# Two matmuls for 644 columns: 322 + 322, or 512 + 132

## The chip, the core and the metric

The kernel runs on one core of one Trainium2 chip. The metric is the device time of one launch in microseconds; lower is better. Before the change it is 2844.88 us, the median of 2 runs (2843.41 to 2846.34).

## What is computed

One step of a trunk of two layers over 128 prompt tokens and 512 latent tokens, width 1024, float32. In short:

```python
def trunk_layer(x, mod, lp, row, col, ctx):
    sh1, sc1, g1, sh2, sc2, g2 = jnp.split(mod[:, None, :], 6, axis=-1)
    h = rmsnorm(x, lp['pre_mix_g']) * (1.0 + sc1) + sh1
    mix, c_kv, k_pe = token_mixing(h, lp, row, col, ctx)
    x = x + g1 * rmsnorm(mix, lp['post_mix_g'])
    h = rmsnorm(x, lp['pre_ffn_g']) * (1.0 + sc2) + sh2
    x = x + g2 * rmsnorm(conv_ffn(h, lp), lp['post_ffn_g'])
    return x, c_kv, k_pe
```

`mod` is silu(c) @ ada_w + ada_b, a vector per group of tokens. `token_mixing` projects h with w_in, runs four branches on parts of it (attention, a convolution module, a gated token MLP, pooling), projects each branch, sums them with sigmoid gates that are taken from h as well, and multiplies by w_out. `conv_ffn` is silu(gate) * value of a 3-tap convolution of h @ ffn_up, then @ ffn_down.

## The kernel before

**Layout.** Features lie on the 128 partitions, tokens along the free dimension. The tokens of both groups stand in one line of TOK = 644 columns: 128 prompt tokens, 2 columns of zeros, 512 latent tokens, 2 columns of zeros. A product writes a tile of 128 output features x 644 columns.

**PSUM sets.** PSUM (`ps`, 8 banks of 512 float32 columns) is used as 4 sets of 2 banks. A tile takes a set: columns 0 to 321 in the first bank, 322 to 643 in the second (HALF = 322). `halves(s)` (L258) is the view of both, and `two` (L270) splits the line in SBUF to match. Semaphores `set_full[s]` and `set_empty[s]` pass a set between TensorE and its reader.

**Precision.** Weights and activations are each split into a high and a low part of type float32r, and a product is the three matmuls hi x hi, lo x hi, hi x lo (L493 to L496). Each goes once per half, so a k-step of a tile is 6 matmuls of 322 columns. For each matmul the profile shows a weight load (LDWEIGHTS, engine PEld) of its own. Products of plain float32 type, in attention and the small sums, appear as two matmuls each.

**The stages of a layer,** with the pairs of halves in each:
- p1: 16 tiles of the input projection, K = 1024 (384 pairs). The first four go k by k through all sets (`first_group`, L502), the rest tile by tile (`product`, L482).
- attention, whose matmuls the change leaves alone, but for the pooling product at L747.
- merge: for each of 8 blocks d of output features, 4 gate tiles from h and 4 branch tiles, 42 k-steps in all (1008 pairs), in the order of MERGE_PLAN. VectorE multiplies and sums the branches.
- out: 8 tiles (192 pairs). up: 44 tiles (1056 pairs), first group and then 10 iterations of 4 tiles. down: 44 k-steps of 4 tiles (528 pairs; `down_chunk`, L821).

**Who feeds TensorE.** SyncE loads weight blocks of 128 x 512 into a ring of 4 slots, GpSimd splits them (L435, L437). ScalarE and VectorE make the high and low parts of the activations, copy the tiles out of PSUM and do the convolutions.

**The ada sums.** The vectors `mod` of later stages are summed in between. ScalarE starts the load of a 128 x 1024 tile (`load_ada`), VectorE multiplies it by the conditioning vector and sums it to 128 x 128 per group (L1246, L1248: 16 instructions for a tile), and TensorE sums over partitions with matmuls of one column (`ada`, L522). They write into spare columns behind the 322 of the first bank of a set, before that set's tile is computed; ScalarE reads them with `keep_ada` (L908). In an up iteration TensorE waits for two such sums ahead of tile 3 (set 3); ScalarE starts their successors' loads when that tile is full; VectorE does them at the head of its next iteration, after the convolutions of tiles 2 and 3. In merge there is one ahead of each gate tile but the first.

All of this order is written out by hand, with each engine's program in its own block.

Of the kernel before, what the change touches and what calls it, by code (L numbers as in the profile page):

```python
# [25 lines left out]
ACT = mybir.ActivationFunctionType  # L26
# [6 lines left out]
SEQ, DEC_SEQ, PAST = 128, 512, 128  # L33
# [20 lines left out]

SAMPLE0 = SEQ + 2
TOK = SAMPLE0 + DEC_SEQ + 2
HALF = TOK // 2
REGIONS = ((0, SEQ, 0), (SAMPLE0, DEC_SEQ, 1))
NBLK = 5
BLOCK_COL = [0] + [SAMPLE0 + P * b for b in range(4)]  # L60
# [78 lines left out]
EDGE = 8  # L139
# [7 lines left out]
def trunk_kernel(nc, x_in, cond_in, w_ada, w_lin, w_merge, w_pair, params_in, tables_in, ctx_ckv, ctx_kpe, const_in,  # L147
                 y_out, ckv_out, kpe_out):
    with ExitStack() as ctx:
# [18 lines left out]
        ones = const[:, P:2 * P]  # L168
# [40 lines left out]
        pool_x = u("pool_x", 8088, PPAD)  # L209
# [9 lines left out]
        br = u("br", A_END, 10 * TOK, shape=[10, TOK])  # L219
# [29 lines left out]
        ada_part = u("ada_part", E0 + 3872 + ADA_SLOTS * D_MODEL, ADA_PARTS * 2 * P, shape=[ADA_PARTS, 2, P])  # L249
# [3 lines left out]
        ps = ctx.enter_context(nc.psum_tensor("ps", [P, 8, 512], F32))  # L253

        def pset(s):
            return ps[:, 2 * s:2 * s + 2, :]

        def halves(s, lo=0, hi=P):  # L258

            return ps[lo:hi, 2 * s:2 * s + 2, 0:HALF]  # L260

        def line(s, n, lo=0, hi=P):

            return pset(s).rearrange("p a b -> p (a b)")[lo:hi, 0:n]
# [3 lines left out]
            return ps[lo:hi, 2 * s + g, 0:(SEQ, DEC_SEQ)[g]]  # L268

        def two(ap):  # L270
            return ap.rearrange("p (a b) -> p a b", a=2)

        def sem(name):
            return ctx.enter_context(nc.semaphore(name))
# [17 lines left out]
        mod_ready = sem("mod_ready")  # L292
# [182 lines left out]
        def _(pe):  # L475
# [4 lines left out]
            def product(L, phase, r, s, blocks, rhs, k_wait=None):  # L480


                total = sum(n for _, _, n in blocks)
                k = 0
                for b, (slot, nth, n) in enumerate(blocks):

                    pe.wait_ge(w_split[slot], ring_round(L, phase, nth + 1) + r)
                    for t in range(n):
                        if k_wait is not None:
                            k_wait(k)  # L490
                        hi, lo = rhs(k)
                        whi, wlo = w_hi[:, slot, t * P:(t + 1) * P], w_lo[:, slot, t * P:(t + 1) * P]
                        for i, (w, a) in enumerate(((whi, hi), (whi, lo), (wlo, hi))):  # L493
                            for j in range(2):
                                last = pe.matmul(ps[:, 2 * s + j, 0:HALF], w, a[:, j * HALF:(j + 1) * HALF],  # L495
                                                 start=(k == 0 and i == 0), stop=(k == total - 1 and i == 2))  # L496
                        k += 1
                    last.then_inc(set_full[s] if b == len(blocks) - 1 else w_used[slot], 1)
# [4 lines left out]
            def first_group(L, phase, rhs, k_wait):  # L503


                for k in range(DC):

                    pe.wait_ge(w_split[k % SLOTS], ring_round(L, phase, k // SLOTS + 1))
                    k_wait(k)
                    hi, lo = rhs(k)  # L510
                    for s in range(4):
                        whi, wlo = w_hi[:, k % SLOTS, s * P:(s + 1) * P], w_lo[:, k % SLOTS, s * P:(s + 1) * P]
                        for i, (w, a) in enumerate(((whi, hi), (whi, lo), (wlo, hi))):
                            for j in range(2):
                                last = pe.matmul(ps[:, 2 * s + j, 0:HALF], w, a[:, j * HALF:(j + 1) * HALF],  # L515
                                                 start=(k == 0 and i == 0), stop=(k == DC - 1 and i == 2))
                        if k == DC - 1:
                            last.then_inc(set_full[s], 1)
                    if k < DC - 1:
                        last.then_inc(w_used[k % SLOTS], 1)  # L520

            def ada(n, part, s, at=0):  # L522

                pe.wait_ge(ada_summed, n)
                for g in range(2):
                    pe.matmul(ps[:, 2 * s, HALF + at + g:HALF + at + g + 1], ada_part[:, part, g, :], ones[:, 0:1], start=True, stop=True)  # L526

            def two_blocks(j):

# [43 lines left out]
            for i in range(ADA_LOADS):  # L573
                pe.wait_ge(ada_pre_loaded[i], 16)
                for t in pre_tiles(i)[0]:
                    for k in range(DC):
                        last = pe.matmul(ps[:, 0, 2 * t:2 * t + 2], ada_pre[:, t, k * P:(k + 1) * P], cond[:, k, :],
                                         start=(k == 0), stop=(k == DC - 1))

            for i in range(ADA_LOADS):  # L580
                for t in pre_tiles(i)[1]:
                    n = t // 2
                    pe.wait_ge(ada_pre_summed, n + 1)
                    for g in range(2):
                        last = pe.matmul(ps[:, 0, 2 * t + g:2 * t + g + 1], ada_pre_part[:, n, g, :], ones[:, 0:1], start=True, stop=True)
            last.then_inc(set_full[0], 1)
            with pe.Fori(0, DEPTH) as L:
# [31 lines left out]
                for b in range(NBLK):  # L619
                    s, bank = (0, b // 2) if b < 4 else (1, 0)  # L620
# [3 lines left out]
                    for c in range(2):  # L624
                        last = pe.transpose(ps[:, 2 * s + bank, (b % 2) * 256 + c * P:(b % 2) * 256 + (c + 1) * P],
                                            br[:, c, BLOCK_COL[b]:BLOCK_COL[b] + P], ident)
# [7 lines left out]
                for c in range(2):  # L634
                    begin(L, "p1", c, uses[c])
                    uses[c] += 1
                    for b in range(NBLK):
                        for g in range(2):
                            out = ps[64 * g:64 * g + 64, 2 * c + min(b, 1), max(b - 1, 0) * P:max(b - 1, 0) * P + P]
                            last = pe.matmul(out, tok_major[:, b, c * P + 64 * g:c * P + 64 * g + 64],  # L640
                                             ws_t[:, (2 * c + g) * P:(2 * c + g + 1) * P], start=True, stop=True)
# [100 lines left out]
                for c in range(2):  # L742
                    begin(L, "expand", 2 + c, 0)
                    pe.wait_ge(pool_ready, L * 2 + (c + 1))
                    w = tables[:, 768 + c * P:768 + (c + 1) * P]
                    for j in range(2):
                        last = pe.matmul(ps[:, 2 * (2 + c) + j, 0:HALF], w, br[:, 8 + c, j * HALF:(j + 1) * HALF], start=True, stop=True)  # L747
                    last.then_inc(set_full[2 + c], 1)
                with pe.Fori(0, N_PAIRS - 1) as p:
                    pair(p, lambda s, k: set_use(L, "pair", s, k) + p * PAIR_USES[s], True)  # L750
# [17 lines left out]
                for c in range(2):  # L768
                    begin(L, "lnback", 2 + c, 0)
                    for b in range(NBLK):  # L770
                        last = pe.transpose(ps[:, 2 * (2 + c) + min(b, 1), max(b - 1, 0) * P:max(b - 1, 0) * P + P],
                                            conv_tok[:, b, c * P:(c + 1) * P], ident)
# [3 lines left out]
                with pe.Fori(0, DC) as d:  # L776
                    b0 = gate = 0
                    for s, half, branch in MERGE_PLAN:
# [9 lines left out]
                        else:  # L788
                            first, n = BRANCH_CHUNKS[branch]
# [34 lines left out]
                def down_chunk(pass_, chunk, nth, slot, par_, start, stop):  # L824

                    pe.wait_ge(w_split[slot], ring_round(L, "down", 1) + nth)
                    pe.wait_ge(a_ready, L * (2 * FFC) + chunk + 1)
                    for s in range(4):
                        if start:
                            begin(L, "down", s, pass_)  # L830
                            if pass_ == 1 and s < 2:
                                ada(L * (2 * ADA) + (2 * ADA - 1 + s), s, s)
                        hi, lo = a_hi[:, par_, :], a_lo[:, par_, :]
                        whi, wlo = w_hi[:, slot, s * P:(s + 1) * P], w_lo[:, slot, s * P:(s + 1) * P]
                        for i, (w, a) in enumerate(((whi, hi), (whi, lo), (wlo, hi))):
                            for j in range(2):
                                last = pe.matmul(ps[:, 2 * s + j, 0:HALF], w, a[:, j * HALF:(j + 1) * HALF],  # L837
                                                 start=(start and i == 0), stop=(stop and i == 2))
                        if stop:
                            last.then_inc(set_full[s], 1)  # L840
                    if not stop:
                        last.then_inc(w_used[slot], 1)

                for q in range(2):
                    c0 = q * FFC
# [12 lines left out]
        def _(ac):  # L858
# [48 lines left out]

            def keep_ada(s, dst, at=0):  # L908

                ac.activation(dst, ps[:, 2 * s, HALF + at:HALF + at + 2], ACT.Copy).then_inc(mod_ready, 1)  # L910

            def column(t, k):
                return t[:, bass.ds(k, 1), :].rearrange("p a b -> p (a b)")
# [12 lines left out]
            with ac.Fori(0, DEPTH) as L:  # L926
# [15 lines left out]
                for t in range(QC + KVC):  # L942
                    s = tile_done(t)
# [24 lines left out]
                for c in range(2):  # L968

                    s = tile_done(10 + 3 * c)  # L970
                    ac.activation(two(br[:, 2 + c, :]), halves(s), ACT.Tanh, scale=0.5).then_inc(set_empty[s], 1)
                    s = tile_done(11 + 3 * c)
                    ac.activation(two(br[:, 4 + c, :]), halves(s), ACT.Copy).then_inc(set_empty[s], 1)
                    copied(s)

                    s = tile_done(12 + 3 * c)
                    ac.wait_ge(pool_x_free, L * 3 + (c + 1))
                    p0, in_first = 2 * EDGE + SEQ, HALF - SAMPLE0
                    ac.activation(pool_x[:, EDGE:EDGE + SEQ], ps[:, 2 * s, 0:SEQ], ACT.Copy)
                    ac.activation(pool_x[:, p0:p0 + in_first], ps[:, 2 * s, SAMPLE0:HALF], ACT.Copy)  # L980
                    ac.activation(pool_x[:, p0 + in_first:p0 + DEC_SEQ], ps[:, 2 * s + 1, 0:DEC_SEQ - in_first], ACT.Copy)\
                        .then_inc(set_empty[s], 1)
                    copied(s)
                assert uses == [4, 4, 6, 6], uses
# [891 lines left out]
```

## Time and profile before

| what | value |
|---|---|
| median of the runs | 2844.88 us |
| span of the profiled execution | 2841.1 us |
| TensorE busy with matmuls | 2507.0 us, 88% |
| weight loads busy | 2325.1 us, 82% |
| VectorE | 1879.8 us, 66% |
| GpSimd | 1292.9 us, 46% |
| ScalarE | 542.6 us, 19% |
| mean granted TensorE clock | 0.930 |

The profiled execution has no time of its own beside its span, which goes from the first to the last instruction. Times in the rows are microseconds from the start of the span. A granted clock of 1.00 is the 2.4 GHz level of TensorE, 0.50 the 1.2 GHz level. A matmul's duration includes its way through the array, so neighbours overlap: the pace is read from starts, or from a count of matmuls over a stretch.

### The profile page before, as it was taken

Reading aid. Unit: us, or ns where it says so; the run is one execution under the profiler, and the core shown is the slowest. Engines: PE = TensorE matmul, PEld = TensorE weight load, DVE = VectorE, ACT = ScalarE, POOL = GpSimd, SP = SyncE. Lnnn points to the kernel's source line nnn. Section 1 sums busy time; section 2 is a strip of 40 time slices with the busy share of each in tenths; the row PEclk is TensorE's granted clock in tenths of the full one; section 3 lists DMA queues with packets and bytes.
Section 4 is the critical chain, followed back from the end, with each engine's and each line's share of the span. In section 5 each row is a group of like instructions: output and inputs, shape, how many; then the busy total and the mean of one; then the engine's idle time right before and its main releaser. Section 6 shows DMA issues by size and latency. Waiting matters only on the chain.

```text
span 2841.1 us, 46397 instructions
## 1 busy us (share of the span) xinstructions
PE 2507.0 (88%) x15092; PEld 2325.1 (82%) x15092; DVE 1879.8 (66%) x3376; ACT 542.6 (19%) x977; POOL 1292.9 (46%) x1232
## 2 busy tenths in 40 slices
PE   6897889999977889989969888899999789999896
PEld 6894458999977888889969644699999688888896
DVE  5458757667457777776463886666673577777665
ACT  0203431110022111112221144311011211111221
POOL 1458204555524444445525751155554244444452
PEclk9998999999978999999969999899999699999998
DMA  5210102333311222222202001133332122222221
GB/s 193 63 51 12 46 16 87 105 113 105 102 53 49 89 89 89 89 82 67 70 27 86 31 10 37 46 106 112 109 108 82 34 75 89 88 86 88 78 67 56
DMA packets 101499, 211.85 MB, mean 75 GB/s; under 512 B 11232, under 2 KB 18848, under 8 KB 101408
## 3 DMA queue, kind: packets, MB, share of 16 engines
q1 hardware_dynamic: 84832, 151.66, 18.3%
q10 hardware_dynamic: 16576, 59.02, 6.1%
q8 instruction: 51, 0.84, 0.1%
q14 instruction: 40, 0.33, 0.0%
HBM read 207.71 MB, written 2.93 MB: 74 GB/s over the span
## 4 chain that ended last, share of the span: by engine, by line
PE 52%; DVE 24%; DVEq 12%; issue 5%; ACT 4%; ACTq 1%
PE ps L495 23%; DVE ada_part L1248 11%; PE ps L837 9%; PE ps L515 6%; DVEq L1253 5%; PE ps L712 3%; DVEq L1671 3%; PE ps L563 2%; PE ps L526 2%; DVE ada_part L1246 2%; DVEq L1677 1%; PE ps L658 1%; DVE macc L1618 1%; PE ps L701 1%; DVE mtmp L1614 1%
## 5 line engine op out<-in xcount | busy, mean ns | idle before, releaser
L435 POOL TENSOR_SCALAR w_hi<-w_raw 128x512 fp32r<-128x512 f32 x552 | 366.5, 664 | 1335.6 <-PE ps L495 364.8
L437 POOL TENSOR_TENSOR w_lo<-w_raw,w_hi 128x512 fp32r<-128x512 f32 x552 | 753.5, 1365 | 81.4 <-issue 1.1
L495 PE MATMUL ps<-h_hi,w_hi 128*128 128x322 f32 x2688 | 646.1, 322 | 0.0
L495 PE MATMUL ps<-h_lo,w_hi 128*128 128x322 f32 x2688 | 637.4, 319 | 0.0
L495 PE MATMUL ps<-h_hi,w_lo 128*128 128x322 f32 x2688 | 632.2, 317 | 0.0
L1248 DVE SCALAR_TENSOR_TENSOR ada_part<-ada_raw,cond,ada_part 128x128 f32<-128x128 f32 x1344 | 531.5, 445 | 38.9
L495 PEld LDWEIGHTS ps<-h_lo,w_hi 128*128 128x128 f32 x2688 | 472.6, 196 | 0.0
L495 PEld LDWEIGHTS ps<-h_hi,w_lo 128*128 128x128 f32 x2688 | 470.7, 196 | 0.0
L495 PEld LDWEIGHTS ps<-h_hi,w_hi 128*128 128x128 f32 x2688 | 469.2, 196 | 1.3 <-issue 1.3
L1691 DVE TENSOR_TENSOR a_lo<-act,a_hi 128x644 fp32r<-128x644 f32 x88 | 127.8, 1454 | 140.7 <-ACT a_hi L1166 139.6
L1674 DVE SCALAR_TENSOR_TENSOR up_y<-up_x,par,up_y 128x644 f32<-128x644 f32 x176 | 176.5, 1043 | 14.7 <-issue 13.6
L837 PE MATMUL ps<-a_hi,w_hi 128*128 128x322 f32 x704 | 164.9, 316 | 15.7 <-DVE a_lo L1691 15.7
L526 PEld LDWEIGHTS ps<-const,ada_part 128*128 128x128 f32 x384 | 59.9, 224 | 134.2 <-DVE ada_part L1248 134.1
L526 PE MATMUL ps<-const,ada_part 128*128 128x1 f32 x384 | 63.2, 274 | 119.8 <-DVE ada_part L1248 118.9
L837 PE MATMUL ps<-a_lo,w_hi 128*128 128x322 f32 x704 | 164.0, 314 | 0.0
L837 PE MATMUL ps<-a_hi,w_lo 128*128 128x322 f32 x704 | 163.9, 314 | 0.0
L837 PEld LDWEIGHTS ps<-a_hi,w_hi 128*128 128x128 f32 x704 | 120.3, 193 | 18.1 <-DVE a_lo L1691 17.8
L1614 DVE SCALAR_TENSOR_TENSOR mtmp<-gate_t,ps 128x644 f32<-128x644 f32 x48 | 39.4, 822 | 141.4 <-PE ps L495 141.4
L910 ACT ACTIVATE mod<-ps 128x2 f32 (+1 forms) x96 | 16.5, 172 | 609.3 <-PE ps L495 592.9
L1669 DVE TENSOR_SCALAR up_y<-up_x,par 128x644 f32<-128x644 f32 x88 | 58.4, 705 | 104.2 <-ACT up_x L1148 104.2
L1155 ACT ACTIVATE up_t<-up_y 128x644 f32<-128x644 f32 x44 | 32.7, 743 | 466.6 <-DVE up_y L1674 466.6
L837 PEld LDWEIGHTS ps<-a_lo,w_hi 128*128 128x128 f32 x704 | 120.6, 192 | 0.0
(200 smaller groups left out, 3666.2 us busy)
## 6 DMA issues: line engine op xcount, KB each, us to landing
w_raw<-in_w_lin_dram SPq DMA_DIRECT2D x360, 256.0 KB, 2.6
ada_raw<-in_w_ada_dram ACTq DMA_DIRECT2D x96, 512.0 KB, 3.8
w_raw<-in_w_merge_dram SPq DMA_DIRECT2D x144, 256.0 KB, 2.7
ada_pre<-in_w_ada_dram ACTq DMA_DIRECT2D x4, 2048.0 KB, 23.3
w_raw<-in_w_merge_dram SPq DMA_DIRECT2D x48, 128.0 KB, 2.0
pw<-in_w_pair_dram SPq DMA_DIRECT2D x8, 640.0 KB, 3.9
x<-in_x_dram SPq DMA_DIRECT2D x8, 322.0 KB, 7.1
out_y_dram<-x SPq DMA_DIRECT2D x8, 322.0 KB, 2.3
```

Of the source, the lines that this page charges most:

```text
L435: pool.tensor_scalar(w_hi[:, s, 0:n * P], raw, 1.0, 0.0, ALU.mult, ALU.add)
L437: pool.tensor_tensor(w_lo[:, s, 0:n * P], raw, w_hi[:, s, 0:n * P], ALU.subtract).then_inc(w_split[s], 1)
L495: last = pe.matmul(ps[:, 2 * s + j, 0:HALF], w, a[:, j * HALF:(j + 1) * HALF], start=(k == 0 and i == 0), stop=(k == total - 1 and i == 2))
L515: last = pe.matmul(ps[:, 2 * s + j, 0:HALF], w, a[:, j * HALF:(j + 1) * HALF], start=(k == 0 and i == 0), stop=(k == DC - 1 and i == 2))
L526: pe.matmul(ps[:, 2 * s, HALF + at + g:HALF + at + g + 1], ada_part[:, part, g, :], ones[:, 0:1], start=True, stop=True)
L712: pe.matmul(ps[0:V_HEAD, 7, :], v_pair[:, b, vs], probs_t[:, b, :], start=(b == 0), stop=(b == 4))
L837: last = pe.matmul(ps[:, 2 * s + j, 0:HALF], w, a[:, j * HALF:(j + 1) * HALF], start=(start and i == 0), stop=(stop and i == 2))
L1248: last = dv.scalar_tensor_tensor(out=acc[:, g, :], in0=w[:, k * P:(k + 1) * P], scalar=cond[:, k, g:g + 1], in1=acc[:, g, :], op0=ALU.mult ...
L1253: dv.drain()
L1671: dv.drain()
L1674: last = dv.scalar_tensor_tensor(out=up_y[:, j, :], in0=up_x[:, j, 1 + tap:1 + tap + TOK], scalar=col("ffn_dw", v, tap), in1=up_y[:, j, :] ...
L1691: dv.tensor_tensor(a_lo[:, n % 2, :], src, a_hi[:, n % 2, :], ALU.subtract).then_inc(a_ready, 1)
```

## The change

A tile's 644 columns go to its set as 512 (a full bank) and 132 instead of 322 and 322. The set's content becomes one unbroken line, so `halves` is the first 644 columns of the two banks and `two` does nothing. The ada columns move behind the 132 of the second bank. The copy for pooling reads the 512 latent columns in one instruction instead of two.

```diff
-HALF = TOK // 2
+BANK = 512
+REST = TOK - BANK
+PARTS = ((0, BANK), (BANK, REST))
...
         def halves(s, lo=0, hi=P):
-            return ps[lo:hi, 2 * s:2 * s + 2, 0:HALF]
+            return line(s, TOK, lo, hi)
...
         def two(ap):
-            return ap.rearrange("p (a b) -> p a b", a=2)
+            return ap
...
                         for i, (w, a) in enumerate(((whi, hi), (whi, lo), (wlo, hi))):
-                            for j in range(2):
-                                last = pe.matmul(ps[:, 2 * s + j, 0:HALF], w, a[:, j * HALF:(j + 1) * HALF],
+                            for j, (c0, width) in enumerate(PARTS):
+                                last = pe.matmul(ps[:, 2 * s + j, 0:width], w, a[:, c0:c0 + width],
                                                  start=(k == 0 and i == 0), stop=(k == total - 1 and i == 2))
...
-                    pe.matmul(ps[:, 2 * s, HALF + at + g:HALF + at + g + 1], ada_part[:, part, g, :], ones[:, 0:1], start=True, stop=True)
+                    pe.matmul(ps[:, 2 * s + 1, REST + at + g:REST + at + g + 1], ada_part[:, part, g, :], ones[:, 0:1], start=True, stop=True)
...
-                ac.activation(dst, ps[:, 2 * s, HALF + at:HALF + at + 2], ACT.Copy).then_inc(mod_ready, 1)
+                ac.activation(dst, ps[:, 2 * s + 1, REST + at:REST + at + 2], ACT.Copy).then_inc(mod_ready, 1)
...
-                    p0, in_first = 2 * EDGE + SEQ, HALF - SAMPLE0
+                    p0 = 2 * EDGE + SEQ
                     ac.activation(pool_x[:, EDGE:EDGE + SEQ], ps[:, 2 * s, 0:SEQ], ACT.Copy)
-                    ac.activation(pool_x[:, p0:p0 + in_first], ps[:, 2 * s, SAMPLE0:HALF], ACT.Copy)
-                    ac.activation(pool_x[:, p0 + in_first:p0 + DEC_SEQ], ps[:, 2 * s + 1, 0:DEC_SEQ - in_first], ACT.Copy)\
+                    ac.activation(pool_x[:, p0:p0 + DEC_SEQ], pset(s).rearrange("p a b -> p (a b)")[:, SAMPLE0:SAMPLE0 + DEC_SEQ], ACT.Copy)\
                         .then_inc(set_empty[s], 1)
```

The loop over the halves is changed in the same way in `first_group`, `down_chunk` and the pooling product. Lines behind the head of the file are two later in the changed kernel (L495 becomes L497), behind the pooling copy one.

TensorE's order ahead of tile 3 of an up iteration, before (the two sums of L526, then the tile's k-steps; ISA rows are waits):

```order
L817 ISA
L524 ISA
L526 MATMUL ps<-const,ada_part 128x1 x2
L524 ISA
L526 MATMUL ps<-const,ada_part 128x1 x2
L495 MATMUL ps<-h_hi,w_hi 128x322 x2
L495 MATMUL ps<-h_lo,w_hi 128x322 x2
L495 MATMUL ps<-h_hi,w_lo 128x322 x2
```

The same place in the changed kernel:

```order
L819 ISA
L526 ISA
L528 MATMUL ps<-const,ada_part 128x1 x2
L526 ISA
L528 MATMUL ps<-const,ada_part 128x1 x2
L497 MATMUL ps<-h_hi,w_hi 128x512
L497 MATMUL ps<-h_hi,w_hi 128x132
L497 MATMUL ps<-h_lo,w_hi 128x512
L497 MATMUL ps<-h_lo,w_hi 128x132
L497 MATMUL ps<-h_hi,w_lo 128x512
L497 MATMUL ps<-h_hi,w_lo 128x132
```

Nothing is moved: the same number of matmuls stands in the same places, and two equal ones have become a wide and a narrow one.

## Rows read from the trace of the kernel before

**Rows 1.** The page: busy times, and TensorE's busy tenths and granted clock in 40 slices

```profile
PE 2507.0 (88%) x15092; PEld 2325.1 (82%) x15092; DVE 1879.8 (66%) x3376; ACT 542.6 (19%) x977; POOL 1292.9 (46%) x1232
...
PEclk9998999999978999999969999899999699999998
```

**Rows 2.** Groups by line (busy us, mean ns, idle before), then TensorE's waits (us, times, longest)

```profile
L495 PE MATMUL ps<-h_hi,w_hi 128*128 128x322 f32 x2688 | 646.1, 322 | 0.0
L837 PE MATMUL ps<-a_hi,w_hi 128*128 128x322 f32 x704 | 164.9, 316 | 15.7 <-DVE a_lo L1691 15.7
...
PE ps L526 <- DVE ada_part L1248: 118.9, 42, 8.4
```

**Rows 3.** Windows: us, busy and count of PE, PEld, DVE, ACT, POOL, then PEclk, DMA share, GB/s

```profile
118.26:146.86 28.60, 28.60 (x194) 28.60 (x193) 10.36 (x10) 6.92 (x10) 16.14 (x16) 1.00 0.26 74
223.11:225.79 2.68, 2.68 (x26) 2.68 (x24) 2.18 (x6) 0.80 (x1) 2.36 (x3) 1.00 0.01 3
...
562.95:603.22 40.27, 39.31 (x264) 38.78 (x264) 27.72 (x56) 4.32 (x8) 21.65 (x24) 1.00 0.36 108
...
954.46:1241.78 287.32, 257.03 (x1602) 254.88 (x1601) 227.44 (x386) 34.65 (x64) 139.67 (x128) 0.93 0.28 88
995.18:1000.90 5.72, 5.72 (x22) 5.72 (x23) 4.39 (x7) 1.34 (x2) 1.45 (x2) 0.50 0.00 0
```

**Rows 4.** L675, L712 and the end of a run of L495: ns min/median/max; L712's timeline

```profile
L675 PE MATMUL ps<-pw,ckv x192: 272/275/377, 223.1 to 1762.9; 128*128 128x128 f32 x192
...
L712 PE MATMUL ps<-probs_t,v_pair x160: 592/592/1116, 262.4 to 1801.8; 128*64 128x512 f32 x160
...
L495 PE MATMUL ps<-h_hi,w_lo x2: 308/311/314, 989.3 to 989.4; 128*128 128x322 f32 x2
...
267.75 1.45 PE L712 MATMUL ps<-probs_t,v_pair 128*64 128x512 f32 x3
269.04 0.38 PE L713 MATMUL ps<-probs_tp,v_pair 128*64 128x128 f32 x2
```

**Rows 5.** Timeline of the weight loads behind an ada sum in merge (start us, us)

```profile
562.95 0.52 PEld L526 LDWEIGHTS ps<-const,ada_part 128*128 128x128 f32 x4 [0.34 <-DVE ada_part L1248]
563.39 0.30 PEld L495 LDWEIGHTS ps<-h_hi,w_hi 128*128 128x128 f32 x2
563.65 0.34 PEld L495 LDWEIGHTS ps<-h_lo,w_hi 128*128 128x128 f32 x2
```

**Rows 6.** Timeline in merge: TensorE at the third ada of a d, VectorE's sum

```profile
581.45 0.46 PE L495 MATMUL ps<-br_hi,w_lo 128*128 128x322 f32 x2
582.80 0.61 PE L526 MATMUL ps<-const,ada_part 128*128 128x1 f32 x4 [0.89 <-DVE ada_part L1248]
...
576.31 6.43 DVE L1248 SCALAR_TENSOR_TENSOR ada_part<-ada_raw,cond,ada_part 128x128 f32<-128x128 f32 x14
```

**Rows 7.** Timeline in up: TensorE around two ada waits, VectorE's sums ahead of the second

```profile
1026.14 0.46 PE L495 MATMUL ps<-h_hi,w_lo 128*128 128x322 f32 x2
1030.16 1.13 PE L526 MATMUL ps<-const,ada_part 128*128 128x1 f32 x8 [3.56 <-DVE ada_part L1248]
...
1039.62 0.46 PE L495 MATMUL ps<-h_hi,w_lo 128*128 128x322 f32 x2
...
1061.10 0.46 PE L495 MATMUL ps<-h_hi,w_lo 128*128 128x322 f32 x2
1065.58 1.73 PE L526 MATMUL ps<-const,ada_part 128*128 128x1 f32 x8 [4.02 <-DVE ada_part L1248]
...
1054.87 11.18 DVE L1248 SCALAR_TENSOR_TENSOR ada_part<-ada_raw,cond,ada_part 128x128 f32<-128x128 f32 x28
```

**Rows 8.** Timeline: TensorE behind the long waits of p1, out and down

```profile
197.30 0.77 PE L640 MATMUL ps<-ws_t,tok_major 128*64 128x128 f32 x10 [1.84 <-DVEq L1474]
...
801.48 0.60 PE L526 MATMUL ps<-const,ada_part 128*128 128x1 f32 x4 [3.56 <-DVE ada_part L1248]
...
1266.94 0.75 PE L837 MATMUL ps<-a_hi,w_hi 128*128 128x322 f32 x2 [4.34 <-DVE a_lo L1691]
```

More of the change, by code:

```diff
@@ L513, in first_group @@
                         for i, (w, a) in enumerate(((whi, hi), (whi, lo), (wlo, hi))):
-                            for j in range(2):
-                                last = pe.matmul(ps[:, 2 * s + j, 0:HALF], w, a[:, j * HALF:(j + 1) * HALF],
+                            for j, (c0, width) in enumerate(PARTS):
+                                last = pe.matmul(ps[:, 2 * s + j, 0:width], w, a[:, c0:c0 + width],
                                                  start=(k == 0 and i == 0), stop=(k == DC - 1 and i == 2))
@@ L745, in _ @@
                     w = tables[:, 768 + c * P:768 + (c + 1) * P]
-                    for j in range(2):
-                        last = pe.matmul(ps[:, 2 * (2 + c) + j, 0:HALF], w, br[:, 8 + c, j * HALF:(j + 1) * HALF], start=True, stop=True)
+                    for j, (c0, n) in enumerate(PARTS):
+                        last = pe.matmul(ps[:, 2 * (2 + c) + j, 0:n], w, br[:, 8 + c, c0:c0 + n], start=True, stop=True)
                     last.then_inc(set_full[2 + c], 1)
@@ L835, in down_chunk @@
                         for i, (w, a) in enumerate(((whi, hi), (whi, lo), (wlo, hi))):
-                            for j in range(2):
-                                last = pe.matmul(ps[:, 2 * s + j, 0:HALF], w, a[:, j * HALF:(j + 1) * HALF],
+                            for j, (c0, width) in enumerate(PARTS):
+                                last = pe.matmul(ps[:, 2 * s + j, 0:width], w, a[:, c0:c0 + width],
                                                  start=(start and i == 0), stop=(stop and i == 2))
```

## The prediction

> **What bounds the kernel now.** I read the page first. TensorE is busy for 2507 of the 2841.1 us span at an almost full clock [rows 1], so its pace is the first question. The groups by line come next: nearly all its matmuls are the 322-column ones, 8064 of them in the three h groups of L495 alone, and the one large wait is at L526, where TensorE waits 118.9 us for VectorE's ada_part [rows 2]. The code has 3168 pairs of halves in a layer: p1 384, merge 1008, out 192, up 1056, down 528. That is 6336 in two layers, 12,672 matmuls.
>
> Then the pace, from stretches without a wait. In 118.26 to 146.86, 192 such matmuls take 28.60 us: 0.149 us each, 0.298 a pair [rows 3]. At 2.4 GHz 322 columns would be 0.134, so 0.015 more passes than a column a cycle needs. Under the 1.2 GHz level, 22 starts take 5.72 us (0.260 to 0.268 each), about the 0.268 of 322 cycles: there nothing is added [rows 3].
>
> Last, where TensorE doesn't set the pace. In up VectorE's ada sums come 3.6 to 4.0 us late in each iteration; in merge about 1 us, once per d [rows 6, 7].
>
> **The change part by part.** The sum is made against the profiled execution, span 2841.1 us; the median of the runs, 2844.88, lies 3.8 above it, and I add the difference to that median.
>
> The instructions and the columns stay the same: 12,672 matmuls, each with its own weight load, now 512 and 132 wide by turns. So all depends on what a matmul costs as a function of its width.
>
> *The narrow one.* A weight load can't be shorter than its own time. In L675, 128-column f32 matmuls, 24 take 223.11 to 225.79 = 2.68 us, 0.112 each [rows 3]. That these loads also limit the fp32r kind is seen where a run of one-column matmuls ends: two L495 loads together take 0.30 us instead of the usual 0.34, so the second starts 0.11 after the first (0.30 less the 0.19 of one load), against 0.15 in a row of 322s [rows 5]. So 0.11 is the floor of an fp32r load too. A narrow matmul streams for only 132/322 x 0.146 = 0.060 us. While it streams the load for the next wide one runs, and that load can't have begun before: in a row of 322s each load starts as the matmul before it starts, none is two ahead. Interval after a narrow start: 0.112. Nothing in this trace is a 132-column fp32r matmul, so the upper bound is that of the nearest fp32r rows, 0.149, which no fp32r pair undercuts; it would mean that two such neighbours carry a cost of their own beside the load.
>
> The Trainium skill's page "TensorE: Matmul & The Clock Gate", section "LDWEIGHTS (loading the stationary operand)", gives columns / 1.2 in ns, 107 for 128. By that rule the narrow one would be 0.107 to 0.110; the trace agrees, with 0.112.
>
> *The wide one.* Durations give the time of the stream. Between f32 matmuls of 128 and 512 columns the medians go from 275 to 592 ns [rows 4]: 0.826 ns for a column, two cycles, and 0.167 left over. Three of 512 in a row take 267.75 to 269.04, 0.430 each: 0.427 and 0.003 [rows 4]. The fp32r one lasts 311 ns; less 0.167 that is 0.144 to 0.146 for 322 columns, not 0.134. So the stream itself is slow by a tenth. It isn't the load beside it that takes the time: the last matmul before the wait at 989.4, with no load behind it, is among those of 308 to 314 [rows 4]. Three prices then: the excess is per column (512 x 0.453 = 0.232, with 0.003: 0.235); fixed (0.213 + 0.015 = 0.228); or gone (0.216, as the f32 rows have it). An excess that is hidden at 1.2 GHz, where a column takes twice as long, looks like a limit on columns per time, so I take 0.235.
>
> A pair: 0.235 + 0.112 = 0.347 instead of 0.298, 0.049 more. Ends: 0.216 + 0.112 = 0.328 (+0.030), and 0.235 + 0.149 = 0.384 (+0.086).
>
> *What of it lies on the path,* one layer:
> - p1: 384 x 0.049 = 18.8. The wait before L640 (1.84 idle [rows 8]) takes in most of tiles 12 and 13, 48 pairs: -1.8. Sum 17.0.
> - merge: 1008 x 0.049 = 49.4. A d takes 40.27 [rows 3]: 252 x 0.149 = 37.5, 12 one-column matmuls at 0.112 = 1.3, and 1.4 of waits. 1.05 of it is at the third ada, 581.75 to 582.80, behind a VectorE chain that ends with its sum at 582.74 and began with the branch tile 60 matmuls earlier [rows 6]. Those 30 pairs are 1.5 later, so this wait goes, and most of the rest: -1.3 x 8. Sum 39.0.
> - out: 192 x 0.049 = 9.4. The wait before tile 2's ada, 3.56 idle [rows 8], takes in 72 pairs, -3.5; with the wait gone the clock need not fall behind it, about 3.4 us at half speed, -1.7. Sum 4.2.
> - up: first group and the first wait's part, 120 pairs, 5.9. Then 9 iterations, now 287.32/8 = 35.9 each [rows 3]. The loop is closed over VectorE: tile 3 is full, ScalarE loads the next ada tiles, VectorE does its convolutions and both sums, TensorE gets the sum. From the last start of tile 3 (1039.76) to the next ada (1065.58) is 25.8, after the shorter cold stretches 25.4 [rows 7]. Tiles 0 to 2 are beside this: 21.5 now, 72 x 0.347 = 25.0 then, still inside 25.4. On the loop are only the 8 one-column matmuls, 0.9, and 24 pairs, 24 x 0.347 - 0.1 = 8.2. The wait shrinks from about 4 to 0.4, and behind it the clock no longer drops to the 1.2 GHz level, where it now spends some microseconds of each iteration (0.50 in 995.18 to 1000.90, after a 4 us idle; in merge, with idles of 1 us, it is 1.00) [rows 3]. An iteration: 0.9 + 8.2 + 25.4 = 34.5, 1.4 less than now. Sum 5.9 - 12.6 = -6.7. A slower TensorE makes this stage faster.
> - down: 528 x 0.049 = 25.9; of the few long waits (4.34 idle at 1266.94 [rows 8]) two take in about 24 pairs each: -2.4. Sum 23.5.
>
> A layer: 17.0 + 39.0 + 4.2 - 6.7 + 23.5 = 77.0; both: 154. 2844.9 + 154 = 2999 us.
>
> *The rest costs nothing that shows.* ScalarE and VectorE read 644 columns of a set as before; the halves were two runs, now one and a bit. Pooling's copy has two instructions less per layer, and ScalarE is 19% busy. The ada columns move to the other bank of the same set. POOL (46% busy) and the DMAs keep their order and gain slack. Were the reads of the sets slower by 0.1 us each, some 300 of them would cost under 30 us even uncovered; nearly all stand beside TensorE's work on other sets.
>
> **The ends, by the same stages.** At +0.030 a pair: p1 10.1, merge 21.2, out 1.9, up -13.3, down 14.4, so 34 a layer, 2913 us. At +0.086: p1 31, merge 76, out 11, up 30 (tiles 0 to 2 then outlast VectorE's chain, 38 an iteration), down 43: 191 a layer, 3227.
>
> **Rivals.**
> 1. *The cost is a straight line in the columns* (a fixed part per matmul and a part per column, the load never the limit). Then 512 + 132 costs what 322 + 322 does, 0.298, and the time stays 2845: not slower. For it: the 0.015 looks like a fixed part. Against it: the 0.112 of 128-column and of one-column matmuls, and the 0.11 between fp32r loads [rows 3, 5]. The Trainium skill's same page, section "Back-to-back issue gap", has for load and matmul pairs about 81 ns at 128 columns and 131 at 512; by this rule a straight line between them gives 212 ns for either split, no change. The trace doesn't agree, with 112, 149 and 430.
> 2. *The narrow pays more than its load,* the 0.149 of its fp32r neighbours: 3227 us. For it: no fp32r interval here is shorter. Against it: the spacing of loads in rows 5.
> 3. *A full bank is what streams well:* the excess goes and the narrow's load hides two ahead, 0.216 + 0.058 = 0.274 a pair, -0.024. In p1, merge, out and down 2112 pairs a layer would give back 51 us: 2743. Against it: no load in the trace runs two ahead. It decides only if the interval after a narrow start is under 0.08.
>
> **How the numbers follow.** Mine, with a wide one anywhere from 0.216 to 0.249 (the excess per column, and the 0.015 besides) and a narrow one at 0.112, is 2913 to about 3080: 0.82. Rival 2: 0.08. Rival 1: 0.06. Rival 3: 0.02. The last 0.02 is that waits take in more than I count. The predicted time is 2999. The range, 2915 to 3085, leaves out the rivals and a little of my own case at either edge. A measurement here can tell about 2% (57 us) from no change: slower by more 0.90, within 0.08, faster 0.02.
>
> **What would show it.** In the new profile: 512-column fp32r starts followed by the narrow one 0.23 later, the narrow followed by the next wide 0.11 later; weight loads as many as before; the 192 matmuls of a p1 pair of tiles in 33.3 us instead of 28.6; a merge d of 45 instead of 40.3; an up iteration of 34 to 35 with a wait under 1 us at its ada and a clock near 1.00; TensorE's wait for ada_part down from 119 to under 40 us. Wrong would be: the narrow at 0.06 or at 0.149; or an up iteration above 36, which would say that VectorE's chain had stretched too.

## The result and the profile after

The changed kernel takes 2983.38 us (median of 2 runs, 2981.44 to 2985.32) against 2844.88 before: a ratio of 1.0496, 95% interval 1.0476 to 1.0516. It is slower by 138.5 us.

The page of the changed kernel: busy times, TensorE's granted clock in 40 slices, and the chain that ended last, by engine.

```profile
span 2983.4 us, 46393 instructions
...
PE 2748.6 (92%) x15092; PEld 2295.8 (77%) x15092; DVE 1862.2 (62%) x3376; ACT 543.3 (18%) x973; POOL 1300.3 (44%) x1232
...
PEclk9998999999988999999969999899999799999998
...
PE 67%; DVE 14%; DVEq 9%; issue 4%; ACT 3%; ACTq 1%
```

As many matmuls and weight loads as in [rows 1], and 242 us more of busy TensorE, nearly all in the mixed groups of wide and narrow. The other engines do what they did. The chain of waits now runs over TensorE for two thirds of the span; before it was half (52%). Groups by line, then TensorE's waits at the ada sums, which answer to [rows 2]:

```profile
L497 PE MATMUL ps<-h_hi,w_hi 128*128 128x512 f32 (+1 forms) x2688 | 690.9, 338 | 0.0
L839 PE MATMUL ps<-a_hi,w_hi 128*128 128x512 f32 x704 | 178.5, 335 | 9.2 <-DVE a_lo L1692 9.2
...
PE ps L528 <- DVE ada_part L1249: 32.1, 19, 4.9
```

The wait for ada_part fell from 118.9 to 32.1 us. So 87 us of waiting went, and the kernel is still 138 longer: the price of the widths alone is well above what the total shows. Windows of the changed kernel (columns as in [rows 3]): 96 pairs of p1, one d of merge, eight iterations of up.

```profile
121.17:154.08 32.91, 32.91 (x194) 28.75 (x193) 9.18 (x10) 6.62 (x9) 16.08 (x16) 1.00 0.21 61
590.18:634.37 44.19, 44.19 (x262) 38.66 (x262) 27.23 (x56) 4.32 (x8) 22.44 (x24) 1.00 0.32 98
1014.72:1298.58 283.86, 277.59 (x1601) 241.65 (x1600) 229.12 (x386) 34.73 (x64) 138.37 (x128) 0.98 0.28 89
```

32.91/96 = 0.343 a pair, where before had 0.298. A d takes 44.19 instead of 40.27. An up iteration takes 283.86/8 = 35.5 instead of 35.9: there the longer tiles cost nothing.

How the 0.343 is made is seen in a timeline of the changed kernel, first TensorE's matmuls (x2: a wide one and its narrow one, merged), then the loads:

```profile
629.91 0.50 PE L497 MATMUL ps<-h_hi,w_lo 128*128 128x512 f32 x2
630.25 0.51 PE L497 MATMUL ps<-br_hi,w_hi 128*128 128x512 f32 x2
...
631.27 0.45 PE L497 MATMUL ps<-br_hi,w_hi 128*128 128x512 f32 x1
...
629.85 0.30 PEld L497 LDWEIGHTS ps<-h_hi,w_lo 128*128 128x128 f32 x2
630.19 0.30 PEld L497 LDWEIGHTS ps<-br_hi,w_hi 128*128 128x128 f32 x2
```

Two loads take 0.30 together: one alone is 0.19, so the second starts 0.11 after the first, at once. Then there is a gap until 0.34 after the first. Loads are spaced 0.11, 0.23, 0.11, 0.23. The 0.23 is the stream of the wide matmul; the 0.11 is a load that nothing could shorten, since only a narrow matmul ran beside it. The starts of the matmuls themselves mislead here: the wide one is recorded only 0.06 after the narrow one (when that has streamed), lasts 0.45, and the next narrow one starts 0.28 after it. Of its 0.45, 0.232 is the stream and 0.167 the way through the array [rows 4]; the 0.05 left I take for the wait for its own weights (in halfwide below, where that load is halved, the wide one lasts 0.39). The load row shows it directly.

Stage by stage, from the first matmul of each stage to the first of the next in the timelines, mean of the two layers, us:

| stage | before | changed | difference | predicted |
|---|---|---|---|---|
| p1 | 127.3 | 141.9 | +14.6 | +17.0 |
| attention | 205.6 | 205.4 | -0.2 | 0 |
| merge | 334.8 | 368.3 | +33.5 | +39.0 |
| out | 67.4 | 70.1 | +2.7 | +4.2 |
| norms | 39.9 | 40.2 | +0.3 | 0 |
| up | 393.8 | 396.7 | +2.9 | -6.7 |
| down | 172.7 | 190.8 | +18.1 | +23.5 |
| a layer | | | +71.9 | +77.0 |

Two layers give 143.8; the start and the norms behind each layer make up for 1.5 of it, and the spans differ by 142.3.

### The profile page after: what moved, and what is told of

Read it like the earlier page. It is cut to its first block, busy times and chain, and to the rows that moved or that the text cites. A ratio compares the mean times of both kernels' runs of the same rounds, so it can differ in the third digit from the quotient of the medians.

```text
span 2983.4 us, 46393 instructions
## 1 busy us (share of the span) xinstructions
PE 2748.6 (92%) x15092; PEld 2295.8 (77%) x15092; DVE 1862.2 (62%) x3376; ACT 543.3 (18%) x973; POOL 1300.3 (44%) x1232
## 4 chain that ended last, share of the span: by engine, by line
PE 67%; DVE 14%; DVEq 9%; issue 4%; ACT 3%; ACTq 1%
PE ps L497 38%; PE ps L839 10%; PE ps L517 7%; DVE ada_part L1249 6%; DVEq L1254 3%; PE ps L714 3%; DVEq L1672 3%; PE ps L565 2%; PE ps L528 1%; PE ps L660 1%; DVEq L1678 1%; DVEq L1524 1%; DVE ada_part L1247 1%; PE ps L690 1%; PE ps L703 1%
## 5 line engine op out<-in xcount | busy, mean ns | idle before, releaser
L497 PE MATMUL ps<-h_hi,w_hi 128*128 128x512 f32 (+1 forms) x2688 | 690.9, 338 | 0.0
L497 PE MATMUL ps<-h_lo,w_hi 128*128 128x512 f32 (+1 forms) x2688 | 689.6, 338 | 0.0
L497 PE MATMUL ps<-h_hi,w_lo 128*128 128x512 f32 (+1 forms) x2688 | 689.0, 337 | 0.0
L497 PEld LDWEIGHTS ps<-h_hi,w_hi 128*128 128x128 f32 x2688 | 410.2, 193 | 58.2 <-issue 1.3
L497 PEld LDWEIGHTS ps<-h_lo,w_hi 128*128 128x128 f32 x2688 | 409.3, 192 | 59.3
L497 PEld LDWEIGHTS ps<-h_hi,w_lo 128*128 128x128 f32 x2688 | 408.3, 192 | 60.4
L839 PE MATMUL ps<-a_hi,w_hi 128*128 128x512 f32 x704 | 178.5, 335 | 9.2 <-DVE a_lo L1692 9.2
L1675 DVE SCALAR_TENSOR_TENSOR up_y<-up_x,par,up_y 128x644 f32<-128x644 f32 x176 | 174.3, 1032 | 14.6 <-issue 13.6
L839 PE MATMUL ps<-a_hi,w_lo 128*128 128x512 f32 x704 | 179.2, 335 | 0.0
L839 PE MATMUL ps<-a_lo,w_hi 128*128 128x512 f32 x704 | 178.7, 335 | 0.0
L1670 DVE TENSOR_SCALAR up_y<-up_x,par 128x644 f32<-128x644 f32 x88 | 65.4, 785 | 107.6 <-ACT up_x L1149 107.6
L839 PEld LDWEIGHTS ps<-a_hi,w_lo 128*128 128x128 f32 x704 | 106.3, 191 | 15.8
L1167 ACT ACTIVATE a_hi<-act 128x644 fp32r (+1 forms) x88 | 65.4, 745 | 275.4 <-PE ps L839 275.1
```

The lines of the kernel that those rows point to most:

```text
L497: last = pe.matmul(ps[:, 2 * s + j, 0:width], w, a[:, c0:c0 + width], start=(k == 0 and i == 0), stop=(k == total - 1 and i == 2))
L839: last = pe.matmul(ps[:, 2 * s + j, 0:width], w, a[:, c0:c0 + width], start=(start and i == 0), stop=(stop and i == 2))
L1167: ac.activation(a_hi[:, n % 2, :], src, ACT.Copy).then_inc(a_part, 1)
L1675: last = dv.scalar_tensor_tensor(out=up_y[:, j, :], in0=up_x[:, j, 1 + tap:1 + tap + TOK], scalar=col("ffn_dw", v, tap), in1=up_y[:, j, :] ...
```

## The experiments

The theory: a matmul interval can't be shorter than the weight load that runs beside it, 0.108 us for 128 columns of float32r, and a stream costs 0.453 ns a column. By this estimate width is free down to about 238 columns (0.108/0.453) and costs below. Where VectorE closes the loop, in up, it is nearly free altogether. All kernels but the two with halved loads can place the parts at any split: the first part at the end of bank 0, the second at the start of bank 1, so that the set is one line in each.

```diff
-PARTS = ((0, BANK), (BANK, REST))
+def parts(phase):
+    w = FIRST[phase]
+    both = ((0, 0, BANK - w, w), (1, w, 0, TOK - w))
+    return [both[j] for j in J_ORDER]
...
-            return line(s, TOK, lo, hi)
+            w = FIRST[phase]
+            return pset(s).rearrange("p a b -> p (a b)")[lo:hi, BANK - w:BANK - w + TOK]
```

**The layout without the widths.** `FIRST` is 322 for all stages.

> All stages 322 + 322 again, but the two parts lie in one unbroken line across the two banks (first part at the end of bank 0, second at the start of bank 1), the ada columns in the second bank and the pooling copy in one piece, as in the changed kernel. Load-floor theory (a narrow matmul can't be shorter than the weight load behind it, 0.108 us; all the rest of the change is free): 2845, within 10. Rival, that the reads of a set in one line or the ada columns in the other bank cost: up to the whole difference, 2983; a share of it would show here.

2847.69 us, ratio 1.0013 (1.0004 to 1.0023). Reading a set in one line, the ada columns in the other bank and the joined pooling copy cost about 4 us, by the interval 1 to 7, of the 138. As the main cause the rival is out.

**Uneven, but not narrow.** `FIRST` is 388.

> All stages 388 + 256. Load-floor theory: 256 columns stream 0.116 us, over the 0.108 of a load, so a pair costs its 644 columns, 0.298: 2845, within 10, although the parts are unequal. Rival, that uneven parts cost by their unevenness (a line from 322 + 322 to 512 + 132): 66/190 of the difference of 138, 2893.

2842.58 us, ratio 1.0004 (0.9995 to 1.0014): no change, where a price on unevenness would be 48 us. The loads of this kernel:

```profile
640.23 0.31 PEld L505 LDWEIGHTS ps<-br_hi,w_hi 128*128 128x128 f32 x2
640.52 0.31 PEld L505 LDWEIGHTS ps<-br_lo,w_hi 128*128 128x128 f32 x2
```

0.31 less 0.19: the second load starts 0.12 after the first, now held by the 256-column stream (0.116) and not by the load. A pair is 0.295.

**One step narrower.** `FIRST` is 452.

> All stages 452 + 192. Load-floor theory: wide 0.207, narrow 0.108 instead of 0.087 + 0.002, a pair 0.315 to 0.317, 0.019 over before; by stages p1 +6.6, merge +13, out +2, up -5 to 0, down +8 a layer: 2890 to 2905. Rival, cost by unevenness: 130/190 of 138, 2939. Rival, a straight line in columns: 2845.

2921.58 us, ratio 1.028 (1.0262 to 1.0297). The pair is as expected, 0.32:

```profile
640.97 0.30 PEld L505 LDWEIGHTS ps<-h_lo,w_hi 128*128 128x128 f32 x2
641.29 0.30 PEld L505 LDWEIGHTS ps<-h_hi,w_lo 128*128 128x128 f32 x2
...
987.79:1277.56 289.77, 271.64 (x1601) 254.35 (x1601) 226.36 (x385) 34.68 (x64) 140.68 (x128) 0.93 0.28 87
```

p1 (+6.5 a layer against 322 + 322), merge (+12.6), out (+2) and down (+7.4) are within 1 us of what was expected. The total is 17 over the upper end, and the miss is again in up, +6.7 where -5 to 0 was expected: 36.2 an iteration, although the widths are cheaper than in the changed kernel. The window shows why: the granted clock is 0.93, against 0.98 in the changed kernel's up. TensorE is idle for 2.1 us ahead of nearly all the ada sums here, with the clock at the 1.2 GHz level behind all but one of these waits; in the changed kernel it is idle for 0 to 1.2. Attention gives another 2.6 a layer, and its cause stays open.

**Up alone.** 512 + 132 in up, 322 + 322 elsewhere.

> 512 + 132 in up alone, 322 + 322 elsewhere (laid out as in line322). Theory that up is closed over VectorE and its wait takes in the longer tiles: up +3 a layer, as in the changed kernel, 2851, between 2840 and 2856. Rival, that the cost goes by the number of pairs (up has a third of them): 2845 + 46 = 2891.

2850.61 us, ratio 1.0024 (1.0013 to 1.0036), and up alone is 3 us longer a layer, 396.7 against 393.7 in line322. The total is 3 us above line322, for a third of all pairs, whose share of the 138 would be 46.

**The narrow part first.** `J_ORDER` is (1, 0) with 512.

> The changed kernel with the narrow part first, 132 columns and then 512 for each weight block (order of issue alone; the layout stays). Load-floor theory: the load behind a narrow start is exposed whichever it belongs to: 2983, within 8. Rival, that the cost lies in the change of weight block behind a narrow matmul (the load of the same block again would be free): now the narrow is followed by the same block, and the time falls toward 2845.

2988.64 us, ratio 1.0507 (1.049 to 1.0525). It doesn't matter whether the load behind the narrow start brings a new block or the same one again. The page still counts a load for every matmul.

**Half a load, at the wide matmuls.** The changed kernel, in which all wide matmuls but the first and the last of a tile load and use 64 columns of their weight block and leave out the other 64 output features. `m` is the number of weight columns:

```diff
-                                last = pe.matmul(ps[:, 2 * s + j, 0:width], w, a[:, c0:c0 + width],
+                                m = P // 2 if j == 0 and not ((k == 0 and i == 0) or (k == total - 1 and i == 2)) else P
+                                last = pe.matmul(ps[0:m, 2 * s + j, 0:width], w[:, 0:m], a[:, c0:c0 + width],
```

> The changed kernel (512 + 132), in which the wide matmuls load and use only the first 64 columns of their weight block (all but the first and the last of a tile, 91% of them), so that half of the output features get only those two products: left out on purpose. Load-floor theory: the load that a narrow matmul waits behind is halved, 0.054 us, under the 0.060 of its stream, so a pair is 0.234 + 0.060 = 0.294 and the time falls back to 2835 to 2860. Rival, that a narrow fp32r matmul itself takes 0.108 whatever is loaded beside it: 2983.

2843.14 us, ratio 1.0000 (0.999 to 1.001). The whole difference is gone, with the same widths and as many matmuls. Its timeline:

```profile
640.36 0.46 PE L498 MATMUL ps<-br_hi,w_lo 128*64 128x512 f32 x2
...
640.30 0.25 PEld L498 LDWEIGHTS ps<-br_hi,w_lo 128*64 128x64 f32 x2
640.60 0.25 PEld L498 LDWEIGHTS ps<-br_hi,w_hi 128*64 128x64 f32 x2
```

0.25 less 0.19: the narrow matmul's load now starts 0.06 after the halved one, as soon as the 132 columns have streamed, and a pair is back at 0.295.

**Half a load, at the narrow matmuls.** The same edit with j == 1.

> The same halving at the narrow matmuls instead, with the wide ones whole (again half of the output features lack terms, in the last 132 columns). Load-floor theory: the halved load is the one hidden beside a wide matmul, nothing is won: 2983, within 8. Rival, that any saving of load time counts (the loads as a whole are the limit): about as low as with halved wide ones, under 2900.

2981.89 us, ratio 1.0491 (1.0473 to 1.0508). Its loads are shorter too, but a pair stays at 0.34:

```profile
640.39 0.25 PEld L498 LDWEIGHTS ps<-h_hi,w_hi 128*128 128x128 f32 x2
640.73 0.25 PEld L498 LDWEIGHTS ps<-h_lo,w_hi 128*128 128x128 f32 x2
```

The second load of each row is the halved one (0.14 long), and it still starts 0.11 after the first. The saved load is the hidden one. These two runs settle the cause of the change: what costs is the load for the wide matmul, with only a narrow one to hide it.

**Less for VectorE in up.** The two kernels with 322 + 322 and 512 + 132 once more, and in up each ada sum takes only the first half of its terms and leaves out the rest:

```diff
-                        both_slots(lambda slot: ada_use(L, slot, (2 * DC, DC)[slot] + 1) + i)
+                        both_slots(lambda slot: ada_use(L, slot, (2 * DC, DC)[slot] + 1) + i, DC // 2)
```

> As line322 (322 + 322), with VectorE's ada sums in up over only the first half of their terms (16 of 32 multiply-adds an iteration left out, so that these ada values are wrong). Theory that up is closed over VectorE: 7 us less of it an iteration brings the loop under TensorE's own 29.5, no wait at ada is left, and an iteration falls from 35.9 to 29.6 to 30.5: 2725 to 2745.

> As cut322, with 512 + 132 in all stages. Theory: without VectorE's cover up now pays 0.0446 for each of its pairs, 33.8 an iteration against 29.6, about +43 a layer instead of +3: the gap to cut322 is about 215 to 225, against 138 between the two kernels of the change. Rival, that the longer tiles cost little in up for a reason of their own (the clock, the reads of the sets): the gap stays near 138.

2727.75 us (ratio 0.9601, 0.9585 to 0.9617) and 2938.54 us (1.0338, 1.0321 to 1.0356): the gap is 210.8, 4 under the range given. Two ada sums in a row of the first kernel, then of the second:

```profile
979.94 1.06 PE L537 MATMUL ps<-const,ada_part 128*128 128x1 f32 x8
1009.57 1.03 PE L537 MATMUL ps<-const,ada_part 128*128 128x1 f32 x8
```

```profile
1010.51 1.00 PE L537 MATMUL ps<-const,ada_part 128*128 128x1 f32 x8
1044.33 1.00 PE L537 MATMUL ps<-const,ada_part 128*128 128x1 f32 x8
```

29.6 and 33.8 us an iteration, both as expected: 4.2 apart, the price of 96 pairs. Up differs by 40 a layer (374.3 against 334.2) instead of 2.9. So the widths have their full price in an iteration of up, and VectorE's part of the loop hid it.

**The ada sums behind their tile.** In merge, out and up the one-column matmuls go behind the k-steps of the tile instead of ahead of them; VectorE has the time of the tile more.

```diff
+                    if b == len(blocks) - 1 and tail is not None:
+                        last = tail()
                     last.then_inc(set_full[s] if b == len(blocks) - 1 else w_used[slot], 1)
...
-                            for t in range(2):
-                                ada(L * (2 * ADA) + (ADA + 3 + t) + i * 2, t, j, "up", 2 * t)
-                        product(L, "up", i * 2 + 2, j, two_blocks(j), h_part)
+                            for t in range(2):
+                                last = ada(L * (2 * ADA) + (ADA + 3 + t) + i * 2, t, j, "up", 2 * t)
+                            return last
+                        product(L, "up", i * 2 + 2, j, two_blocks(j), h_part, tail=both_sums if j == 3 else None)
```

> As line322, but in merge, out and up TensorE does the ada sums behind the k-steps of their tile instead of ahead of them, so that it no longer stands before them. Theory that TensorE's waits at ada are slack that the widths use: merge loses its 1.3 a d (21 us in all), out 3.5 a layer (7), an up iteration falls from 35.9 to VectorE's own work, about 32 (9 to 10 iterations a layer, 70 to 80): 2735 to 2760. Rival, that the waits only move to another place: 2845.

> As late322, with 512 + 132 in all stages. Theory: with no wait left to take it in, nearly every pair shows its 0.0446 us: merge +45, p1 +15, out +8.6, down +18, up +22 (33.8 an iteration against about 32) a layer, 218 over late322: about 2960, and the gap to late322 is clearly larger than the 138 between the two kernels of the change. Rival, that the widths cost 138 whatever the waits: late322 + 138.

2762.74 us (ratio 0.9715, 0.9699 to 0.9731) and 2937.04 us (1.0328, 1.031 to 1.0345). The first is faster than both kernels of the change, though 3 us over the range I gave: against line322, merge gains 19.6 a layer and out 6.5, more than expected, up 15.8, less than half of it. The gap of 174 is larger than 138, but not 218. Three iterations of up in each:

```profile
973.56:1076.01 102.45, 93.51 (x602) 92.72 (x601) 91.58 (x145) 12.98 (x24) 53.22 (x48) 0.95 0.28 92
```

```profile
972.62:1074.76 102.14, 101.88 (x603) 88.93 (x602) 91.30 (x145) 13.02 (x24) 53.30 (x48) 1.00 0.29 92
```

34.15 and 34.05 us an iteration, the same for either width. VectorE is busy for 30.5 of it and in its short waits for most of the rest, and in late322 the chain that ended last runs in this stretch over its sums and convolutions: it sets the pace by its own work, which I had taken for 32. TensorE with 512 + 132 is busy for 34.0 of the 34.05, and with 322 + 322 it waits 3 us, now once an iteration in the k-steps of tile 0 (the last row):

```profile
1008.21 0.74 ACT L1171 ACTIVATE up_t<-up_y 128x644 f32<-128x644 f32 x1 [18.13 <-DVE up_y L1690]
1008.49 0.62 POOL L445 TENSOR_SCALAR w_hi<-w_raw 128x512 fp32r<-128x512 f32 x1 [11.31 <-ACTq L1156]
...
1010.98 0.90 PE L505 MATMUL ps<-h_hi,w_hi 128*128 128x322 f32 x2 [2.98 <-POOL w_lo L447]
```

GpSimd's w_lo, the releaser named there, is late because of VectorE as well. The weight slot is handed back by ScalarE (L1156), which stands behind its tanh of VectorE's convolution and so waits for it; only then does GpSimd split the next block. So up still hides the widths (+4.4 a layer), and the growth of the gap is that of the waits lost in merge (+42.7 instead of 33.5) and out (+8.7 instead of 2.7).

**The best of both.** The late sums with 388 + 256.

> The ada sums behind the k-steps as in late322, with 388 + 256. A pair was 0.295 in w388 against 0.298 with halves, so where TensorE sets the pace (p1, merge, out, down, some 2100 pairs a layer) 0.003 a pair is won: 13 us under late322 at most, 2750; a ratio to before of 0.967 to 0.972. Rival, that the 0.003 is taken back by waits: as late322, 0.9715.

2747.56 us, ratio 0.9671 (0.9658 to 0.9684): faster than before by 3.3%, and below late322 (the intervals, 0.9658 to 0.9684 and 0.9699 to 0.9731, don't meet, but the two were timed on different occasions, each against the kernel before). Merge is 313.0 a layer against 316.0, p1 126.1 against 127.8, down 168.9 against 170.5. Why 388 + 256 is 0.003 a pair cheaper than 322 + 322 was not tested.

## Why the prediction was right, and where not

The forecast was 2999, with 2915 to 3085; the time is 2983.4. By its own steps:

- *The floor of the narrow matmul,* 0.112. Right in kind and nearly in size: the loads stand 0.109 apart on the mean of merge. It was argued from the spacing of two loads in [rows 5]; halfwide and halfnarrow show it as the cause.
- *The wide matmul,* 0.235, with the excess per column. The wide stream keeps the loads 0.235 apart. Fixed or gone (0.228, 0.216), the excess would have given 0.337 or 0.325 a pair with this floor; it is 0.343, 0.347 was said. So nearly all that was off is the floor, by 0.003 to 0.004: the extra of a pair is 0.0449 (32.91 less 28.60, over 96) where I had 0.049, which is 26 us of the 154 before what the waits take in.
- *How it would look.* I said that the narrow start would follow the wide one by 0.23 and the next wide one the narrow by 0.11. The records have 0.28 and 0.06. The sum is right and the place is not: a wide matmul is recorded as started while it still waits for its weights. Whoever had checked the prediction by these starts alone would have found "the narrow at 0.06", which I had named as proof against it. It is the load rows that answer.
- *Merge, p1 and out.* With the measured 0.0449 for a pair the same steps give 34.9, 15.4 and 3.7; measured 33.5, 14.6 and 2.7. The wait at the third ada is gone: 12 one-column matmuls and 126 pairs fill the whole 44.19 of a d.
- *Down.* 528 x 0.0449 = 23.7, less 2.4: 21.3. Measured 18.1. The long waits gave back 3 us more than I took.
- *Up,* the step that failed. I said 34.5 us an iteration and a wait of 0.4 with a clock near 1.00, -6.7 a layer. It is 35.5 by the window (35.4 from ada to ada), and +2.9. The mechanism holds (up512, cut322, cut512); the size of VectorE's part did not. I took 25.4 from the last start of tile 3 to the next ada, as the value after the shorter cold stretches. The trace before has it the other way round. Two iterations of it, the first with the longer stretch at 1.2 GHz (columns as in [rows 3]):

```profile
993.74:1030.16 36.42, 32.86 (x200) 32.59 (x200) 28.21 (x49) 4.33 (x8) 17.77 (x16) 0.91 0.28 86
1030.16:1065.58 35.42, 31.40 (x201) 31.13 (x201) 28.66 (x49) 4.34 (x8) 17.12 (x16) 0.95 0.29 89
```

In the first, with a granted clock of 0.91, VectorE's part is 25.4; in the second, with 0.95, it is 25.8. With no such stretch in the changed kernel it is 26.1. So five of the eight iterations, at full clock, take 35.3: 0.7 more than forecast for VectorE's part, 0.1 for the ada and tile 3 (9.2 for my 9.1). In the other three the clock still falls behind a wait and tile 3 takes 1.6 longer, but VectorE's part is then only 24.9, so such an iteration is longer by just 0.4.

In the changed kernel's up, TensorE around a wait:

```profile
1084.19 0.50 PE L497 MATMUL ps<-h_hi,w_lo 128*128 128x512 f32 x2
1085.88 1.13 PE L528 MATMUL ps<-const,ada_part 128*128 128x1 f32 x8 [1.19 <-DVE ada_part L1249]
...
1087.25 0.50 PE L497 MATMUL ps<-h_lo,w_hi 128*128 128x512 f32 x2
1087.59 0.75 PE L497 MATMUL ps<-h_hi,w_lo 128*128 128x512 f32 x2
...
1062.33 2.18 DVE L1670 TENSOR_SCALAR up_y<-up_x,par 128x644 f32<-128x644 f32 x2 [3.00 <-ACT up_x L1149]
1062.34 1.30 POOL L439 TENSOR_TENSOR w_lo<-w_raw,w_hi 128x512 fp32r<-128x512 f32 x1
...
1097.88 1.29 POOL L439 TENSOR_TENSOR w_lo<-w_raw,w_hi 128x512 fp32r<-128x512 f32 x1
1099.20 1.14 DVE L1670 TENSOR_SCALAR up_y<-up_x,par 128x644 f32<-128x644 f32 x2 [4.59 <-ACT up_x L1149]
```

A wait of 1.19 is still there, and from 1087.59 on a pair's 0.50 has become 0.75: the clock has fallen. The last four rows are VectorE's first two instructions behind tile 3, with GpSimd's split of a weight block: at 1062, behind a tile 3 at full clock, the split runs beside them and they take 2.18; at 1099, behind a cold tile 3, it ends just before them and they take 1.14. All eight iterations go by this, and it is 1.0 of the 1.2 between 26.1 and 24.9. Behind a faster tile 3 VectorE's work falls beside GpSimd's, and part of the gain is lost there. That GpSimd beside it is what stretches VectorE fits all these rows but was not tested by a run. The rest of the stage's miss is its first iteration: it still waits 4.9 us for its sum with the clock down behind it, and takes 38.2 (36.9 before) instead of 34.5.

- *Rivals.* The straight line in columns (no change) falls by w388 and w452 together: free with a narrow part of 256 columns, not with 192. With it falls, for this kernel, the no-change reading of the Trainium skill's "TensorE: Matmul & The Clock Gate", section "Back-to-back issue gap"; its figures of 81 ns at 128 columns and 131 at 512 would, as an estimate on a straight line between them, make a wide and a narrow about 212 ns, where this kernel's take 343. Rival 2 (the narrow at 0.149) and rival 3 (a load two ahead) have no sign in any trace.

The total came out nearer than its parts, by luck: the extra of a pair was too dear by a tenth, the waits of down gave back more than I took, and up was too cheap by 10 us a layer.

## What to carry to other kernels

Before making matmuls wide, look at what the rest becomes: with a weight load for each matmul, the cost is the sum of max(stream, next load), so two parts of 322 beat 512 + 132, and 388 + 256, with both parts longer than a load, is as good. Price it in the stages where TensorE sets the pace; where another engine closes the loop (up), even 15% more TensorE time is hidden, and what looks like TensorE's wait can be won by placing the awaited matmul later, as late388 does. And read a load-bound stream from its load rows, not from the starts of its matmuls.

## What the runs showed of the hardware

- A load of 128 columns holds the next one off for 0.109 us at the 2.4 GHz level (the changed kernel's merge), of 64 columns for at most 0.06 us (halfwide). The same weight block used twice in a row is loaded twice at full price (narrowfirst).
- A float32r stream passes 0.453 ns a column at 2.4 GHz (144 to 146 ns for 322; 0.23 us for 512), a tenth over a column a cycle; under the 1.2 GHz level the excess is gone [rows 3]. What limits it was not found; a load beside it doesn't [rows 4].
- In the changed kernel's up, six of the ten waits that left TensorE idle for 1.2 us were followed by 3.4 us at 1.2 GHz, and in w452 all but one of the 17 of 2.1 us were, by 3.4 to 6.8 us. A medium wait can cost more behind it than in it: w452's up is slower than the changed kernel's, with cheaper pairs.
- VectorE's two 644-column instructions at L1670 took 2.2 us with GpSimd's w_lo beside them and 1.14 without, in all eight iterations of the changed kernel's up.
